# A third gate column between the steps of attention's last pair, and the first output slab in attention's ring slots

### Which function is being tuned?

```python
def block_tail(x, hm, y_ret, y_na, g1, sh2, sc2, g2, w_ret_out, w_na_out, w_gate, w_o, ...):
    g_ret, g_na = jnp.split(jax.nn.sigmoid(hm @ w_gate), 2, axis=-1)
    mixed = (g_ret * (y_ret @ w_ret_out) + g_na * (y_na @ w_na_out)) @ w_o
...
y_na = neighbourhood_attention(nq * q_scale, nk, nv, cache_na_k[:, l], cache_na_v[:, l], na_rpb[l])
```

### Which lines change?

The last pair's steps take three gate columns (48 pieces in 7 steps) instead of two (32 pieces), and ScalarE copies a half column out in each of the steps 16 to 21 of a layer. A slab is split at steps 18 and 21 instead of step 20. The one column left after the steps waits for the banks of the half columns only; the wait for attention's output banks moves behind it. `WIDE` goes from 56 to 57, so that the first slab of the output projection is loaded into one of attention's two ring slots. The number of slabs split by the end of the first half (J = 0) stays; in the first layer one modulation row group moves on VectorE to a later place.

```diff
-NARROW, WIDE, W_O, LAST = 46, 56, 64, 130
+NARROW, WIDE, W_O, LAST = 46, 57, 64, 130
+GATES_ASIDE = 3
...
         def pieces(p, j):
-            return min(32, -(-(j + 1) * 33 // 5)) if p < NPAIR - 1 else min(32, -(-(j + 1) * 32 // 7))
-        LIN_AT = [[1, 2, 3, 4]] * (NPAIR - 1) + [[1, 3, 5, 6]]
+            return min(32, -(-(j + 1) * 33 // 5)) if p < NPAIR - 1 else min(16 * GATES_ASIDE, -(-(j + 1) * 16 * GATES_ASIDE // 7))
+        LIN_AT = [[1, 2, 3, 4]] * (NPAIR - 1) + [[1, 2, 3, 4, 5, 6]]
...
-        SPLIT_AT = (3, 6, 8, 11, 13, 16, 20)
+        SPLIT_AT = (3, 6, 8, 11, 13, 16, 18, 21)
...
-                def half_columns():
-                    for _ in range(2):
+                def half_columns(n):
+                    for _ in range(n):
...
                 for J in range(2):
-                    for n in range(2 if J == 0 else 0, 4):
-                        if J == 0 and n == 2:
+                    for n in range(GATES_ASIDE if J == 0 else 0, 4):
+                        if J == 0:
                             for i in range(2):
-                                pe.wait_ge(lin_free[i], (l + 1) * 8)
-                        if J == 0 and n == 3:
-                            pe.wait_ge(av_free, (l + 1) * 4 * NPAIR)
+                                pe.wait_ge(lin_free[i], (l + 1) * (6 + GATES_ASIDE))
                         column()
+                    if J == 0:
+                        pe.wait_ge(av_free, (l + 1) * 4 * NPAIR)
...
-                act.activation(gate4[:, 0:2, :], gate4[:, 0:2, :], ACT.Sigmoid)
+                act.activation(gate4[:, 0:GATES_ASIDE, :], gate4[:, 0:GATES_ASIDE, :], ACT.Sigmoid)
                 for J in range(2):
-                    for n in range(2 if J == 0 else 0, 4):
+                    for n in range(GATES_ASIDE if J == 0 else 0, 4):
                         u = U.get()
                         U.release(act.activation(halves(gate4[:, n, :]), u[:, :, 0:HALF], ACT.Sigmoid))
-                        split(2 if J or n == 2 else 1)
+                        split(2)
...
-                            modulation((1, 0)[n - 2] if J == 0 else (1, 1, 1, 0)[n])
+                            modulation(0 if J == 0 else (1, 1, 1, 0)[n])
...
                         if l == 0 and J == 0 and c in (1, 3):
-                            modulation(1)
+                            modulation(1 if c == 1 else 2)
```

More of the change, by code:

```diff
@@ L425, in pieces @@
         def pieces(p, j):
-            return min(32, -(-(j + 1) * 33 // 5)) if p < NPAIR - 1 else min(32, -(-(j + 1) * 32 // 7))
-        LIN_AT = [[1, 2, 3, 4]] * (NPAIR - 1) + [[1, 3, 5, 6]]
+            return min(32, -(-(j + 1) * 33 // 5)) if p < NPAIR - 1 else min(16 * GATES_ASIDE, -(-(j + 1) * 16 * GATES_ASIDE // 7))
+        LIN_AT = [[1, 2, 3, 4]] * (NPAIR - 1) + [[1, 2, 3, 4, 5, 6]]
         def halves_at(i):
-            return [(p, h) for p in range(NPAIR) for h in range(4) if p * 5 + LIN_AT[p][h] == i]
+            return [(p, h) for p in range(NPAIR) for h in range(len(LIN_AT[p])) if p * 5 + LIN_AT[p][h] == i]
         AV_AT = [slice(256, 512), slice(0, 256), slice(256, 384)]
@@ L827, in score @@
                     if p >= 1 and j < 2:
-                        pe.wait_ge(lin_free[j], l * 8 + 2 * p)
+                        pe.wait_ge(lin_free[j], l * (6 + GATES_ASIDE) + 2 * p)
                     nqh, nql, nkh, nkl = nqk[p % 2]
@@ L897, in _ @@
                     if j == 0:
-                        source, done = half_columns(), 0
+                        source, done = half_columns(GATES_ASIDE if p == NPAIR - 1 else 2), 0
                     if i < STEPS and j < 4:
```

### Where does the old version spend its time?

How to read it: one execution, slowest core, us unless ns; L and a number is a source line. 1 busy time by engine, 2 the same in 40 slices (tenths; PEclk the granted TensorE clock), 3 DMA queues, 4 the chain that set the end, 5 groups by cost and what they waited for, 6 DMA issues and landing times.

```text
span 2125.2 us, 33748 instructions
## 1 busy us (share of the span) xinstructions
PE 2097.1 (99%) x13874; PEld 1997.5 (94%) x13874; DVE 1545.4 (73%) x2467; ACT 931.0 (44%) x1482; POOL 101.6 (5%) x195
## 2 busy tenths in 40 slices
PE   7999999999999999999999999999999999999998
PEld 6999999899989999999899999999999899999997
DVE  5688767777756787887877776755854668787786
ACT  5655432476344432332475554235744544233332
POOL 0000001110000000000000000001100000000000
PEclk9999999999999999999999999999999999999999
DMA  7334355424333222222433333532233312222223
GB/s 306 113 116 129 105 169 174 143 93 147 101 134 115 80 80 80 80 80 86 162 132 119 110 112 132 168 127 78 86 119 130 129 60 80 80 80 85 95 80 139
DMA packets 63098, 246.05 MB, mean 116 GB/s; under 512 B 7777, under 2 KB 8065, under 8 KB 60257
## 3 DMA queue, kind: packets, MB, share of 16 engines
q1 hardware_dynamic: 42336, 158.55, 21.5%
q0 software_dynamic: 20608, 85.35, 11.4%
HBM read 230.20 MB, written 13.66 MB: 115 GB/s over the span
## 4 chain that ended last, share of the span: by engine, by line
PE 94%; DVE 3%; ACT 2%; DMA 1%; issue 0%; DVEq 0%; SPq 0%
PE unit L501 11%; PE unit L502 11%; PE unit L503 11%; PE unit L513 10%; PE unit L516 10%; PE unit L514 10%; PE sc L501 4%; PE sc L502 4%; PE sc L503 4%; PE tp L501 4%; PE tp L502 4%; PE tp L503 4%; PE tp L860 1%; PE sc L836 1%; PE unit L887 1%; PE unit L886 1%
## 5 line engine op out<-in xcount | busy, mean ns | idle before, releaser
L1696 DVE TENSOR_TENSOR wl<-raw,wh 128x1024 fp32r<-128x1024 f32 x204 | 246.9, 1221 | 127.6 <-ACT wh L1207 125.7
L513 PE MATMUL unit<-hmh,wh 128*128 128x320 f32 x1120 | 337.8, 309 | 0.8 <-DVE vl L1706 0.4
L514 PE MATMUL unit<-hml,wh 128*128 128x320 f32 x1120 | 337.3, 309 | 0.0
L516 PE MATMUL unit<-hmh,wl 128*128 128x320 f32 x1120 | 255.3, 309 | 0.0
L1207 ACT ACTIVATE wh<-raw 128x1024 fp32r<-128x1024 f32 x204 | 210.1, 1050 | 98.7 <-DMA raw<-w_main 98.6
L1798 DVE CUSTOM_DVE_ANT_0 junk<-ada,csb,par 128x1024 f32<-128x1024 f32 x160 | 205.5, 1285 | 28.8 <-DMA ada<-w_ada 9.0
L513 PEld LDWEIGHTS unit<-hmh,wh 128*128 128x128 f32 x1120 | 210.2, 188 | 1.2 <-issue 1.2
L514 PEld LDWEIGHTS unit<-hml,wh 128*128 128x128 f32 x1120 | 210.3, 188 | 0.0
L516 PEld LDWEIGHTS unit<-hmh,wl 128*128 128x128 f32 x1120 | 187.1, 188 | 0.0
L501 PE MATMUL unit<-wh,hmh 128*128 128x256 f32 (+1 forms) x544 | 178.9, 329 | 1.5 <-ACT qks L1321 1.5
L503 PE MATMUL unit<-wh,hml 128*128 128x256 f32 (+1 forms) x544 | 177.9, 327 | 0.0
(11 more groups left out here) (465 smaller groups left out, 5322.9 us busy)
## 6 DMA issues: line engine op xcount, KB each, us to landing
raw<-w_main SPq DMA_DIRECT2D x276, 512.0 KB, 4.0
ada<-w_ada POOLq DMA_DIRECT2D x80, 512.0 KB, 4.3
first<-w_first SPq DMA_DIRECT2D x8, 1024.0 KB, 19.5
x<-x_keep POOLq DMA_DIRECT2D x3, 2560.0 KB, 10.3
bias<-biases POOLq DMA_DIRECT2D x32, 192.0 KB, 2.7
x_keep<-x POOLq DMA_DIRECT2D x10, 512.0 KB, 2.9
bias<-biases POOLq DMA_DIRECT2D x16, 256.0 KB, 4.1
gains<-g_rows POOLq DMA_DIRECT2D x4, 1024.0 KB, 6.0
```

The costliest lines, as they stand in the source:

```text
L513: pe.matmul(u[:, h, 0:n], a[0], xs[h][0], start=f, stop=False)
L514: pe.matmul(u[:, h, 0:n], a[0], xs[h][1], start=False, stop=False)
L516: mm = pe.matmul(u[:, h, 0:n], a[1], xs[h][0], start=False, stop=z)
L1696: dve.tensor_tensor(wl[slot[i]][:, :], raw[slot[i]][:, :], f32(wh[slot[i]][:, :]), ALU.subtract)\
```

### What were the times without the change?

| | before |
|---|---|
| time, median of 3 runs | 2127.77 us (2127.35 to 2129.45) |
| time of the profiled execution | 2126.99 us |
| its span | 2125.2 us |
| TensorE matmul busy | 2097.1 us (99%) |
| VectorE busy | 1545.4 us (73%) |
| ScalarE busy | 931.0 us (44%) |
| granted TensorE clock | 0.999 |

### What was predicted before the run?

TensorE was taken to bound the kernel, busy 99% of the span. A 2.2 us wait less a 1.5 us saving gave 0.7 us per layer, 1.4 us slower in two: 2129.0 us, 8 in 10 between 2126.0 and 2131.8.

### What happened to the run time?

Change in run time: +0.26%.

| | before | after |
|---|---|---|
| time, median of 11 runs each | 2127.71 us (2127.35 to 2129.55) | 2133.73 us (2131.16 to 2134.88) |
| time of the profiled execution | 2126.99 us | 2133.73 us |
| its span | 2125.2 us | 2131.9 us |
| TensorE matmul busy | 2097.1 us | 2099.4 us |

The ratio is 1.0026, with a 95% interval of 1.0017 to 1.0035: 6.0 us slower.

The account below looks back on a forecast made before the run.

Parts of the forecast that it names:

- main mechanism: Last pair's steps: fuller steps remove TensorE's idle time, but the fourth column's slab, split at step 21, makes TensorE wait.
- the new wait: Before the fourth gate column: its slab is split behind the last half column's copy; TensorE idles about 2.2 us per layer.
- the sum: For that wait: weights ready about 2.7 us after the last piece, TensorE's four remaining matmuls about 0.5 us.
- The saving: Last pair's attention steps: seven pieces a step instead of about 4.6 remove all idle time, guessed 1.5 us per layer.
- in plain sight: Part of TensorE's idle time in the steps visible without the gaps that pipelined records hide: 1.0 us per layer.
- No wait on the first output slab: Output projection: first slab loads as the third column ends, is split some 1 us before use; no wait priced.

### Why was the prediction wrong?

It forecast 2129.0 us, 1.4 us slower and within 0.2%, with a range up to 2131.8; the kernel took 2133.73 us, 6.0 us slower, 0.26%. The direction and the main mechanism were right, its price was too low, and one term was missing.

- **Main cause: the fourth gate column's slab is split behind the last piece.** The last piece is the last three matmuls of gate column that stand between the steps of attention; ScalarE splits the slab (512 KB of weights) after the copy of the last half column, VectorE makes its low part after that, and TensorE, with four matmuls left, stands idle for 2.54 us in each layer. In the kernel before, the slab of the first column after the steps (there the third gate column) was ready 3.3 us ahead, and TensorE stood still for 0.18 us. Shown from both sides: with that split put one step earlier, and nothing else changed, the changed kernel took 2126.74 us, 7.0 us less; with the late split alone put into the kernel before, that one took 2134.72 us, 6.9 us more. The slab itself was there in time: split one step earlier, ScalarE waited for no load.
- **The step that failed: the new wait was put at 2.2 us per layer ("it idles about 2.2 us per layer").** Two things were too small. The idle time is 2.54 us, mainly because 0.25 us pass between the end of the low part's record and TensorE's first matmul, which the sum left out. And the wait was priced by its length alone, while by the medians it costs 3.5 us per layer (7.0 / 2). In the profile of the changed kernel the granted clock is half in the slices right behind the wait of the first layer, and the column there takes 8.65 us where the one in the second layer, at full clock, takes 7.12. Against the kernel before, matched matmul by matmul, a wait with the half clock behind it cost 3.9 us there and one without 2.4. The 3.5 us less the 2.2 forecast are 1.3 us per layer, 2.6 us of the miss.
- **The term that was missing: the modulation row moved in the first layer.** The prediction put no price on it. Two such rows (products with `w_ada` on VectorE, 2.8 us each) now stand behind the fourth merged column, and the next slab's low part comes behind both; TensorE waits 1.6 us for it. The row alone, moved in the kernel before, cost 1.5 us by the medians (the interval just reaches no difference) and 1.86 us matched matmul by matmul. No free place was found for it: behind the last gate column TensorE lost 1.4 us to it, and ahead of the second output slab its data had not landed and TensorE waited 1.4 us too.
- **The saving was sized right.** The guess was 1.5 us per layer, of which 1.0 was in plain sight; matched matmul by matmul it is 1.36 us in either layer, and all idle time in the steps is gone. With the split one step earlier the same match gives 1.36 and 1.35. The medians leave 2.5 us for the two layers (6.0 = 7.0 + 1.5 - 2.5), so 1.25 each; the 0.2 us between this and the match is within what the runs spread.
- **No wait on the first output slab: right.** The output projection follows the last column without a break, 1579.80 to 1580.09 us; its slab's low part was done 1.35 us before (forecast: some 1 us).
- The sum again: 1.4 forecast, 2.6 for the wait, 1.5 for the row, 2 x 0.25 for the saving, 6.0 us. It closes by construction, since the last term (1.5 guessed less 1.25) is what the medians leave.

What stays open: how often the clock falls behind the wait. The start of the changed kernel in its profile, where the change does nothing, also lost 1.35 us, 0.70 of it by 40 us, with a clock of 0.66 between 25 and 30 us, and 0.64 at about 121 us. Variants of the changed kernel whose edits lie far behind the start lost 0.3 to 1.0 us there, the two variants of the kernel before 0.2 us; one profile each doesn't tell whether that is chance. It isn't part of the sum by medians. Whether the change can be made a clear gain wasn't settled either: with the split one step earlier the kernel took 2126.74 us against 2127.81 us, and with the modulation row also put behind the fourth gate column of the second half 2126.45 us; both intervals still hold no difference.

### What carries over to other kernels?

When work is moved under a busy stretch, follow its operands' preparation too: the last weights must be ready before the last work that doesn't need them, and a preparation that stands in an engine's program behind the copy of the last result cannot be. Price a wait of the bounding engine by what it does to the engine's clock as well as by its length. And every piece of work that a change pushes aside needs a place of its own in the sum, with the slack of that place read from its row: a row of 2.8 us on VectorE cost TensorE 1.5 us, about one layer's saving.

### What did the runs show of the hardware?

Idle time of TensorE of 2.5 to 2.6 us behind a full stretch was followed by a granted clock of one half (1.2 GHz) in five of six such waits: the first layer's of the changed kernel, both of the changed kernel with the row put later, and both of the kernel before with the late split. The second layer's wait of the changed kernel was not. After one of the five (the second layer of the run with the row put later) the clock stayed at half about twice as long, 0.50 in three slices of 2 us in a row.

The length of the wait alone doesn't decide it, and these runs give no safe length. None of the four waits of 1.4 to 1.6 us in the first layer had a lower clock right behind it. But where the second layer begins, at about 1060 us, every one of the eight profiles has a wait of 1.9 to 2.1 us, and in four of them the clock fell to half behind it. In one that fell (the changed kernel with the slab split at step 20; stretch and its length in us, busy time of TensorE, its weight loads, VectorE, ScalarE and GpSimd, then the granted clock):

```profile
1060.00:1062.00 2.00, 0.10 (x2) 0.09 (x2) 1.49 (x3) 1.63 (x5) 0.00 (x0) 1.00 0.00 0
1062.00:1064.00 2.00, 2.00 (x10) 1.90 (x11) 1.71 (x3) 1.97 (x4) 0.00 (x0) 0.57 0.00 0
```

In the kernel before, where the clock stayed whole:

```profile
1058.00:1060.00 2.00, 1.00 (x5) 0.50 (x3) 1.56 (x3) 1.74 (x4) 0.00 (x0) 1.00 0.00 0
1060.00:1062.00 2.00, 1.10 (x9) 1.10 (x10) 1.91 (x2) 1.89 (x3) 0.00 (x0) 1.00 0.00 0
1062.00:1064.00 2.00, 2.00 (x10) 1.62 (x10) 1.74 (x4) 1.97 (x7) 0.00 (x0) 1.00 0.01 4
```

There the half clock cost next to nothing: matched matmul by matmul with the kernel before, at most 0.2 us more lag was left at 1207 us than at 1000 us. The waits of 0.8 and 1.1 us that the kernel before has just behind, ending at 1068 and 1076 us, shrink to a single one of about 0.5 us in those four. Behind the fourth gate column's slab the lag stayed, and a wait of 2.5 us cost 3.5, which was not expected.
